# Differential attention: Q and K held once, scores as three 64-row products a component

**Trace summary.** The page is one execution under the profiler, slowest core; times in us unless marked ns, Lnnn a source line. Parts: engine busy times, 40 slices in busy tenths (PEclk is TensorE's granted clock), DMA queues, the critical chain, the costliest instruction groups (busy, mean ns, idle before and its releaser), DMA issues. The chain is left out here.

```text
span 3579.3 us, 60730 instructions
## 1 busy us (share of the span) xinstructions
PE 3174.5 (89%) x20120; PEld 2784.4 (78%) x20120; DVE 1990.3 (56%) x3659; ACT 1402.8 (39%) x2035; POOL 974.7 (27%) x1030
## 2 busy tenths in 40 slices
PE   6999997788679999995999169999999999996898
PEld 4889887587668788884778149998999899995687
DVE  4111110689689999996443674555555455553443
ACT  4000000687657766774222004444444344432332
POOL 2111110445257777774211050100110010000000
PEclk7999998899889999997999559999999999998899
DMA  4222222332254444343333015756666666664221
GB/s 138 74 71 69 73 71 71 126 110 88 80 162 137 149 147 126 126 127 123 106 117 118 0 60 188 223 189 216 200 226 195 208 208 218 202 200 143 97 75 62
DMA packets 307040, 475.91 MB, mean 133 GB/s; under 512 B 40430, under 2 KB 245230, under 8 KB 296174
## 3 DMA queue, kind: packets, MB, share of 16 engines
q1 hardware_dynamic: 288494, 436.66, 37.0%
q0 software_dynamic: 9216, 33.56, 4.0%
q10 hardware_dynamic: 9216, 4.20, 0.4%
HBM read 388.71 MB, written 85.65 MB: 133 GB/s over the span
## 5 line engine op out<-in xcount | busy, mean ns | idle before, releaser
L2003 DVE TENSOR_TENSOR ex_w_lo<-ex_w_st,ex_w_hi 128x2048 fp32r<-128x2048 f32 x192 | 440.3, 2294 | 351.2 <-ACT ex_w_hi L1950 351.2
L2093 PE MATMUL ex_gu_ps<-ex_xt_hi,ex_w_hi 128*128 128x256 f32 x2048 | 575.4, 281 | 13.6 <-PE ex_y_ps L2115 10.9
L2095 PE MATMUL ex_gu_ps<-ex_xt_hi,ex_w_lo 128*128 128x256 f32 x2048 | 572.6, 280 | 0.0
L2094 PE MATMUL ex_gu_ps<-ex_xt_lo,ex_w_hi 128*128 128x256 f32 x2048 | 572.2, 279 | 0.0
L1950 ACT ACTIVATE ex_w_hi<-ex_w_st 128x2048 fp32r<-128x2048 f32 x192 | 366.8, 1911 | 489.9 <-PE ex_y_ps L2115 175.8
L2093 PEld LDWEIGHTS ex_gu_ps<-ex_xt_hi,ex_w_hi 128*128 128x128 f32 x2048 | 385.4, 188 | 20.4 <-issue 20.4
L2095 PEld LDWEIGHTS ex_gu_ps<-ex_xt_hi,ex_w_lo 128*128 128x128 f32 x2048 | 386.1, 189 | 0.0
L2094 PEld LDWEIGHTS ex_gu_ps<-ex_xt_lo,ex_w_hi 128*128 128x128 f32 x2048 | 384.8, 188 | 0.0
L308 DVE COPY pr_stage<-pr_out 128x512 f32<-128x512 f32 x96 | 66.4, 692 | 473.6 <-PE pr_out L346 473.6
L1934 POOL DMA_INDIRECT h_res<-ex_y,ex_tokens_out x32 | 50.9, 1591 | 992.6 <-DVE ex_y L2029 987.8
L1163 DVE CUSTOM_DVE_ANT_0 df_probs<-df_s_ps,df_bias,df_nmax 128x512 f32<-128x512 f32 x384 | 272.6, 747 | 7.6 <-PE df_s_ps L1237 1.6
(11 more groups left out here) (260 smaller groups left out, 7692.2 us busy)
## 6 DMA issues: line engine op xcount, KB each, us to landing
df_bias<-alibi SPq DMA_DIRECT2D x64, 1024.0 KB, 5.4
ex_w_st<-in_w_gate SPq DMA_DIRECT2D x64, 1024.0 KB, 5.0
ex_w_st<-in_w_up SPq DMA_DIRECT2D x64, 1024.0 KB, 5.1
ex_w_st<-in_w_down SPq DMA_DIRECT2D x64, 1024.0 KB, 5.1
feat_t<-pr_stage SPq DMA_DIRECT2D x64, 256.0 KB, 2.4
pr_wst<-in_w_in SPq DMA_DIRECT2D x14, 1024.0 KB, 6.1
pr_xt<-in_x SPq DMA_DIRECT2D x16, 512.0 KB, 3.8
v_tok<-pr_stage SPq DMA_DIRECT2D x32, 256.0 KB, 2.2
```

What stands on the lines that cost most here:

```text
L2003: dve.tensor_tensor(w_lo[r][:, :], w_st[r][:, :], w_hi[r][:, :].bitcast(F32), ALU.subtract).then_inc(wlo_ready, 1)
L2093: pe.matmul(dst, hi[:, k, cols], xt_hi[:, k, :], start=(k == 0), stop=False)
L2094: pe.matmul(dst, hi[:, k, cols], xt_lo[:, k, :], start=False, stop=False)
L2095: mm = pe.matmul(dst, lo[:, k, cols], xt_hi[:, k, :], start=False, stop=(k == KB - 1))
```

**Timings so far.**

| what | us |
|---|---|
| median of 3 runs | 3576.86 |
| lowest and highest run | 3574.72, 3580.14 |
| span of the profiled execution | 3579.3 |
| first and last product of a score chunk (L1235) | 988.5, 1636.1 |
| TensorE's matmuls, busy over the span | 3174.5 |
| VectorE, busy over the span | 1990.3 |

**Task.**

```python
def differential_attention(q, k, v, lam, slopes):
    """q, k: (B, S, H, 2, dh) (q pre-scaled); v: (B, S, H, 2*dh); lam: scalar."""
    ...
    def block(args):
        q_i, i = args
        s = jnp.einsum('bqhcd,bkhcd->bhcqk', q_i, k).astype(jnp.float32)
        qpos = (i * Q_BLOCK + jnp.arange(Q_BLOCK)).astype(jnp.float32)
        dist = jnp.abs(qpos[:, None] - kpos[None, :])
        s = s - slopes[:, None, None, None] * dist
        pr = jax.nn.softmax(s, axis=-1)
        a = pr[:, :, 0] - lam * pr[:, :, 1]
        return jnp.einsum('bhqk,bkhe->bqhe', a.astype(v.dtype), v)
```

**Change tried.** Q and K of a head are loaded once, with component 0 in rows 0 to 63 and component 1 in rows 64 to 127, and each is split once into a high and a low part. A chunk's scores become six products of 64 rows (high by high, high by low, low by high), the two components in turn, on rows 0 to 63 and on rows 64 to 127, each component into a bank of its own. Before the first of them TensorE waits until both banks are free. K of a head takes one load of 128 rows (before: four of 64), and one ScalarE copy and one VectorE subtraction over 128 x 2048 (before: two of each); the loads and the splits of the next head move to one place each. ScalarE rounds Q over 128 x 128 and GpSimd subtracts over 128 x 128 (before: 64 x 256 and 128 x 256). Value products, turning, bias, exponentials and everything else stay.

```diff
-        q_raw = [m.sb(f"q_raw{b}", [P, 2, P]) for b in range(2)]
+        q_raw = [m.sb(f"q_raw{b}", [P, P]) for b in range(2)]
-        k_hi = [m.sb(f"k_hi{i}", [P, 2, SEQ], F32R) for i in range(2)]
-        k_lo = [m.sb(f"k_lo{i}", [P, 2, SEQ], F32R) for i in range(2)]
+        k_hi = [m.sb(f"k_hi{i}", [P, SEQ], F32R) for i in range(2)]
+        k_lo = [m.sb(f"k_lo{i}", [P, SEQ], F32R) for i in range(2)]
-        q_high = [m.sb(f"q_high{b}", [P, 2, P]) for b in range(2)]
-        q_parts = [m.sb(f"q_parts{b}", [P, 2, P], F32R) for b in range(2)]
+        q_hi = [m.sb(f"q_hi{b}", [P, P], F32R) for b in range(2)]
+        q_lo = [m.sb(f"q_lo{b}", [P, P], F32R) for b in range(2)]
...
-        q_dram = feat_t[1, 0:BANK, :].rearrange("(h c d) t -> h d c t", c=2, d=DH)
-        k_dram = feat_t[1, BANK:2 * BANK, :].rearrange("(h c d) t -> h c d t", c=2, d=DH)
+        q_dram = feat_t[1, 0:BANK, :].rearrange("(h f) t -> h f t", f=P)
+        k_dram = feat_t[1, BANK:2 * BANK, :].rearrange("(h f) t -> h f t", f=P)
...
-            def load_k(h, c):
-                for half in range(2):
-                    sp.dma_start(k_st[half * DH:(half + 1) * DH, :], k_dram[h, c]).then_inc(k_loaded, 16)
+            def load_k(h):
+                sp.dma_start(k_st[:, :], k_dram[h]).then_inc(k_loaded, 16)
...
-            load_k(0, 0)
-
-            for half in range(2):
-                sp.dma_start(k_first[half * DH:(half + 1) * DH, :], k_dram[0, 1]).then_inc(k_first_loaded, 16)
+            load_k(0)
...
-                    for half in range(2):
-                        sp.dma_start(q_raw[b][half * DH:(half + 1) * DH, :, :], q_dram[h, :, :, bass.ds(i * P, P)]
-                                     ).then_inc(q_loaded[b], 16)
+                    sp.dma_start(q_raw[b][:, :], q_dram[h, :, bass.ds(i * P, P)]).then_inc(q_loaded[b], 16)
...
                     if numbered(n, 0):
-                        sp.wait_ge(k_lo_ready, 2)
                         load_v(0)
                     if at(i, 0) and h < DIFF_HEADS - 1:
-                        sp.wait_ge(k_lo_ready, 2 * h + 2)
-                        load_k(h + 1, 0)
+                        sp.wait_ge(k_lo_ready, h + 1)
+                        load_k(h + 1)
                     if at(i, 2) and h < DIFF_HEADS - 1:
                         sp.wait_ge(v_lo_ready, h + 1)
                         load_v(h + 1)
-                    if at(i, 3) and h < DIFF_HEADS - 1:
-                        sp.wait_ge(k_lo_ready, 2 * h + 3)
-                        load_k(h + 1, 1)
+
             run(sp, step)
...
-                pool.tensor_tensor(q_parts[b][:, :, :], q_raw[b][:, :, :], q_high[b][:, :, :],
+                pool.tensor_tensor(q_lo[b][:, :], q_raw[b][:, :], q_hi[b][:, :].bitcast(F32),
                                    ALU.subtract).then_inc(q_ready, 1)
...
-            def split_k(h, c):
-                n = 2 * h + c
-                if n == 1:
-                    act.wait_ge(k_first_loaded, 32)
-                else:
-                    act.wait_ge(k_loaded, 32 * max(n, 1))
-                act.activation(k_hi[h % 2][:, c, :], k_first if n == 1 else k_st[:, :], ACT.Copy, scale=EXP_SCALE
-                               ).then_inc(k_hi_ready, 1)
+            def split_k(h):
+                act.wait_ge(k_loaded, 16 * (h + 1))
+                act.activation(k_hi[h % 2][:, :], k_st[:, :], ACT.Copy, scale=EXP_SCALE).then_inc(k_hi_ready, 1)
 
             act.wait_ge(lam_steps, 2)
             act.activation(lam_exp[:, :], lam_dot[:, :], ACT.Exp).then_inc(lam_steps, 1)
-            split_k(0, 0)
-            split_k(0, 1)
+            split_k(0)
...
             def queries_high(m, b):
-                act.wait_ge(q_loaded[b], 2 * turn_of(m, b))
+                act.wait_ge(q_loaded[b], turn_of(m, b))
                 if not isinstance(m, int) or m >= 2:
-                    act.wait_ge(q_ready, m - 1)
-                act.activation(q_high[b][DH:P, :, :].bitcast(F32R), q_raw[b][DH:P, :, :], ACT.Copy).then_inc(q_hi_ready, 1)
+                    act.wait_ge(s_ready, m * 8 - 8)
+                act.activation(q_hi[b][:, :], q_raw[b][:, :], ACT.Copy).then_inc(q_hi_ready, 1)
...
-                if h < DIFF_HEADS - 1 and (at(i, 1) or at(i, 3)):
-                    if h >= 1 and at(i, 1):
+                if h < DIFF_HEADS - 1 and at(i, 2):
+                    if h >= 1:
                         act.wait_ge(s_ready, h * QB * 8)
-                    split_k(h + 1, i // 2)
+                    split_k(h + 1)
...
-            def split_k(h, c):
-                n = 2 * h + c
-                dve.wait_ge(k_hi_ready, n + 1)
-                dve.scalar_tensor_tensor(out=k_lo[h % 2][:, c, :], in0=k_first if n == 1 else k_st[:, :], scalar=EXP_SCALE,
-                                         in1=k_hi[h % 2][:, c, :].bitcast(F32), op0=ALU.mult, op1=ALU.subtract
+            def split_k(h):
+                dve.wait_ge(k_hi_ready, h + 1)
+                dve.scalar_tensor_tensor(out=k_lo[h % 2][:, :], in0=k_st[:, :], scalar=EXP_SCALE,
+                                         in1=k_hi[h % 2][:, :].bitcast(F32), op0=ALU.mult, op1=ALU.subtract
                                          ).then_inc(k_lo_ready, 1)
...
-                if h + 1 < DIFF_HEADS and (at(i, 1) or at(i, 3)):
-                    split_k(h + 1, i // 2)
+                if h + 1 < DIFF_HEADS and at(i, 2):
+                    split_k(h + 1)
...
             def scores(n, b, h, g):
-                for c in range(2):
-                    u = n * 8 + (2 * g + c)
-                    if g == 0 and c == 0:
-                        pe.wait_ge(q_ready, n + 1)
-                        pe.wait_ge(k_lo_ready, 2 * h + 2)
-                    if not isinstance(n, int) or u >= 4:
-                        pe.wait_ge(biased, u - 3)
-                    rows = slice(g * BANK, (g + 1) * BANK)
-                    pe.matmul(s_ps[:, 2 * (g % 2) + c, :], q_parts[b][:, c, :], k_hi[h % 2][:, c, rows],
-                              start=True, stop=False)
-                    pe.matmul(s_ps[:, 2 * (g % 2) + c, :], q_parts[b][:, c, :], k_lo[h % 2][:, c, rows],
-                              start=False, stop=True).then_inc(s_ready, 1)
+
+                if g == 0:
+                    pe.wait_ge(q_ready, n + 1)
+                    pe.wait_ge(k_lo_ready, h + 1)
+                u = n * 8 + 2 * g
+                if not isinstance(n, int) or u >= 4:
+                    pe.wait_ge(biased, u - 2)
+                keys = slice(g * BANK, (g + 1) * BANK)
+                for of_q, of_k in ((q_hi, k_hi), (q_hi, k_lo), (q_lo, k_hi)):
+                    for c in range(2):
+                        rows = slice(c * DH, (c + 1) * DH)
+                        mm = pe.matmul(s_ps[:, 2 * (g % 2) + c, :], of_q[b][rows, :], of_k[h % 2][rows, keys],
+                                       start=(of_k is k_hi and of_q is q_hi), stop=(of_q is q_lo))
+                        if of_q is q_lo:
+                            mm.then_inc(s_ready, 1)
```

More of the change, by code:

```diff
@@ L905, in differential @@
         q_ready = m.sem("q_ready")
-        q_zeros = m.sem("q_zeros")
         bias_loaded = [m.sem(f"bias_loaded{b}") for b in range(2)]
@@ L923, in differential @@
         ticks = m.sem("ticks")
-        k_first_loaded = m.sem("k_first_loaded")
         block = m.block()
-        k_first = v_st[:, :, :].rearrange("p t e -> p (t e)")
-        q_dram = feat_t[1, 0:BANK, :].rearrange("(h c d) t -> h d c t", c=2, d=DH)
-        k_dram = feat_t[1, BANK:2 * BANK, :].rearrange("(h c d) t -> h c d t", c=2, d=DH)
+        q_dram = feat_t[1, 0:BANK, :].rearrange("(h f) t -> h f t", f=P)
+        k_dram = feat_t[1, BANK:2 * BANK, :].rearrange("(h f) t -> h f t", f=P)
         v_dram = v_tok[1].rearrange("(j p) (h e) -> h p j e", p=P, e=P)
@@ L1016, in _ @@
             identity_steps(pool, ident, consts)
-            pool.memset(q_high[0][0:DH, :, :], 0.0).then_inc(q_zeros, 1)
-            pool.memset(q_high[1][0:DH, :, :], 0.0).then_inc(q_zeros, 1)
-            pool.wait_ge(q_zeros, 2)
             def queries(m, b):
```

**Forecast.** VectorE was taken to set the end: its wait of some 18 us, 7 us of K splits and 4 us at the start gave 29, less 3 for later scores; 3577 - 26 = 3551 us, range 3534 to 3580.

**Effect.**

| | median us | range | runs |
|---|---|---|---|
| before | 3578.07 | 3572.12 to 3582.23 | 20 |
| after | 3587.14 | 3578.23 to 3594.94 | 20 |

What follows compares the result with a forecast made beforehand.

Steps and rivals of the forecast that it cites:

- Two products on different halves cost the time of one: TensorE's six 64-row score products per chunk: pairs on different array halves run together, costing three times, 0.70 us.
- TensorE therefore gains 0.24 us a chunk: TensorE in the differential stage: score products take 0.70 us per chunk instead of 0.94, 0.9 us less per block.
- a milder rival: TensorE pauses 0.12 us at each 128-row/64-row change, twice a chunk; only splits remain, about 3567 us; no separate chance.
- The later hand-over takes a few us: Scores come out only after the fifth product and both banks must be free beforehand: 3 us taken back.
- VectorE then sets the end at its own work: Differential stage: with TensorE's products shortened, VectorE sets the end and can give up its own wait, some 18 us.
- VectorE's wait for ScalarE: VectorE's idle time ahead of subtractions of the turned map: 14.1 us ahead of 198, some 18 us over all 256.
- Fewer splits of K and a shorter start give 11 us: Three K splits less for later heads save 7 us on VectorE; one less on each of two engines at stage start, 4.

**Why the prediction was wrong.**

The kernel became 9 us slower (3578.07 to 3587.14 us, ratio 1.0026, 1.0019 to 1.0033), where 3551 us and a range of 3534 to 3580 us had been given. The main cause is what TensorE pays for a change of division, from 128-row to 64-row products or back, two of them in each chunk of 512 keys: 0.30 us a chunk, 31 us of the kernel. With three full-row products in place of the three pairs (which leaves out the separation of the two components, and so the right scores, and keeps the rest as after the change) the kernel took 3556.08 us, and a chunk in which TensorE waits for nothing, timed from one turning of the map to the next, took 2.05 instead of 2.35 us. A step below is the work on one block of 128 queries of one head, four chunks.

**Two products on different halves cost the time of one: right.** The pairs start 0.23 us apart, as single products did before. The Trainium skill, page TensorE: Matmul & The Clock Gate, Part 3, says that products in distinct row groups run concurrently; the trace agrees.

**TensorE therefore gains 0.24 us a chunk: wrong, and this is the step that failed.** The sum gave the changes of division no price of their own; they stood only in a milder rival, at 0.12 us each, which would still have left the kernel at some 3566 us, its terms added up (3577 - 11). They cost 0.15 us each: the chunk with 64-row pairs was 0.30 us longer than with full-row products where it has two changes, and 0.62 us longer (2.75 against 2.13) where the turning was put between the score products and it has four. That is more than the pairs save, and an unhindered chunk went from 2.29 to 2.35 us. The seams show it: 0.15 us in place of 0.06 from the last value product to the first score product, 0.33 in place of 0.23 from the last score product to the turning. At these places the load of the next weights, which before started up to 0.23 us ahead of its product, starts only with it. The Trainium skill, page TensorEngine Tiling (Array Packing), Key Properties, says that changing the tiling mode drains TensorE; the trace agrees in that TensorE pauses at each change, 0.15 us in the mean. How much of it is emptying the array and how much the late load of weights isn't separated. Four chunks pay 1.2 us a step, of which the step grew by 0.6 us (9.7 to 10.3); the rest fell into waits of TensorE.

**The later hand-over takes a few us: too small.** VectorE gets a component's scores only after nearly all of a chunk's products. The kernel before with nothing but this order, and one wait for both banks, took 3587.54 us against 3578.44, 9 us more; its step grew from 9.8 to 10.0 us. The forecast gave it 3 us.

**VectorE then sets the end at its own work: wrong.** TensorE and VectorE were both some 96% busy, but what set the step was a circle through both, from one step's first turning over the later scores and their bias to the next step's first turning. After the change it reads 3.94 us on TensorE to the scores of chunk 2, 1.18 us until VectorE starts on them, 5.17 us of VectorE's work up to the next turning: 10.29 us. Before, it ran over the second turning and ScalarE's copy of it, and took 9.80 us. Each delay on it lengthens the step, though both engines then have idle time: TensorE's busy share fell from 96 to 92%, VectorE's from 96 to 91%. VectorE's wait for ScalarE, put at 18 us and 24.1 us by the trace of the whole stage, did fall, to 8.6 us, but waits for scores took its place: 3.8 us in the stage before, 49.2 after.

**Fewer splits of K and a shorter start give 11 us: right in kind, rather more in size.** The first ratio that VectorE makes in the stage comes 10.0 us earlier (12.9 to 14.3 us in the four other profiles with the new loads), and first steps and changes of head give back another 8.2 us of the 31.5 us that 63 steps of 0.5 us would cost. Part of the start is a wait that the change took out ahead of the load of V, behind which the second block's queries are loaded; that was read from the code and not tried alone. What a head's change gains by fewer splits and what by their other place wasn't separated.

In a step: 0.2 us more by the hand-over, 0.3 us less by three times of products for four (and smaller splits of Q), 0.6 us more by the changes of division; 9.8 to 10.3 us. The kernel without the changes of division came within 5 us of the 3551 that had been forecast, but part of that is luck: the forecast had VectorE's own work as the limit and a third of the price of the hand-over, and a larger gain at the start (12.9 us in that kernel, where 4 had been put down) made up for part of it.

**What stays open.** Making the ratio and the first quarter of the map before the last bias on VectorE was meant to open the circle. It did not: with this edit the kernel after came to 3574.96 us with a step of 10.1 to 10.2 us, the kernel before to 3589.18 us with 10.0 us, and in both the value products now wait for the low part of the last turned quarter. So how fast either kernel would be with the circle open isn't known.

**What to carry to other kernels.**

Two half-height products side by side do cost the time of one, but here each passage between them and full-height products cost 0.15 us. Count the passages and set them against the gain: here a group of 0.7 us between full-height work saved 0.24 us and paid 0.30 for its two. Longer groups of such products would pay less often; no run tried that. When two engines both stand near 96%, look for the circle between them and ask of each edit what it does to the moment at which the first result of a group is handed on, and not only to the sum of an engine's work. A reordering that frees the first waiter pays only if the next instruction in the same queue doesn't wait for the same engine.

**What was not expected of the hardware.**

With four changes of division a chunk (the turning put between the 64-row score products) the granted clock fell. From 1140 to 1155 us it was 1.00, with chunks of 2.75 us and TensorE waiting 1.54 us for the map once a step; from about 1156 us, right after such a wait, it was 0.50, and the first two score pairs behind the turning came 0.52 us apart in place of 0.34. In 1400 to 1500 us the granted clock was 0.50, the lower of the two levels (1.2 GHz), and steps took 19.7 us where the one at full clock had taken 12.6. The kernel took 4052.22 us. The same order over full rows waited 1.1 to 1.7 us once a step too and kept a granted clock of 0.93 to 0.97 in stretches of 100 us from 1000 to 1700 us (3650.31 us), and the kernel after the change, with waits of 0.68 us, kept 1.00 in most stretches. Which of the waits and the pauses at the changes brought the clock down isn't separated by these runs.
